# The residual's reload issued ahead of the second norm's gains, one semaphore for each of its tiles, and the last two attention copies split between two engines

### Which function is being tuned?

```python
def hybrid_layer(h, ...):                       # h: 16 meta tokens and 1024 tokens, each of 1024 float32
    u = rmsnorm(h, norm1_g)
    proj = u @ w_in
    ...
    o_sb = stick_breaking_attention(q, k, v)    # 8 heads of 64
    o_sb = group_rmsnorm(o_sb, sb_norm_g, 8)
    o_hg = hgrn2_chunkwise(...)                 # 4 heads of 128
    o_hg = group_rmsnorm(o_hg, hg_norm_g, 4) * silu(hg_g)
    mix = concatenate([o_sb, o_hg], -1) @ w_out
    h = h + mix                                 # the residual
    u2 = rmsnorm(h, norm2_g)
    return h + (silu(u2 @ w_gate) * (u2 @ w_up)) @ w_down
# then a last rmsnorm with final_norm_g; the meta tokens are dropped
```

### What does the change do?

GpSimd's queue waits for `av_evac` first and issues the eight tiles of the reload, and only then waits for `s_mixed` and issues the load of the gains. Each tile of the reload has a semaphore of its own; VectorE waits for the tile that it adds onto next, in the first column chunk, where it waited for all eight ahead of the first addition. In the attention, VectorE instead of ScalarE makes the second copy of the last two of the 56 pieces.

```diff
--- before.py
+++ after.py
@@ -314,7 +314,8 @@
         s_inv, s_wide, s_spread = signal("s_inv"), signal("s_wide"), signal("s_spread")
         s_mixed = signal("s_mixed")
         m_hi, m_lo = signal("m_hi"), signal("m_lo")
-        x_back, gain2, gain3 = signal("x_back"), signal("gain2"), signal("gain3")
+        x_back = [signal(f"x_back{t}") for t in range(TT)]
+        gain2, gain3 = signal("gain2"), signal("gain3")
         o_proj, o_add = signal("o_proj"), signal("o_add")
         came = {c: signal(f"w{c}_came") for c in "gud"}
         high = {c: signal(f"w{c}_high") for c in "gud"}
@@ -864,7 +865,7 @@
 
 
         NP = len(PIECES)
-        SCALAR_COPIES = 3 * PER_PAIR
+        SCALAR_COPIES = range(3 * PER_PAIR, NP - 2)
 
         def filling(n):
 
@@ -1050,7 +1051,7 @@
                 w = P * len(tiles_of(n))
                 act.wait_ge(t_done.sem, t_done.done(2 * n + 1))
                 nc.scalar.activation(probs_t[:, 0, 0:w], bank(4, w), ACT.Copy).then_inc(pt_first.sem, 1)
-                if n >= SCALAR_COPIES:
+                if n in SCALAR_COPIES:
                     act.wait_ge(t_done.sem, t_done.done(2 * n + 2))
                     nc.scalar.activation(probs_t[:, 1, 0:w], bank(6, w), ACT.Copy).then_inc(pt_second.sem, 1)
                 if n in SUMS_AT:
@@ -1094,7 +1095,7 @@
                 w = P * len(tiles_of(n))
                 if n in SPREAD_AT:
                     head_norm_finish(dve, SPREAD_AT[n], bank(7))
-                if n < SCALAR_COPIES:
+                if n not in SCALAR_COPIES:
                     dve.wait_ge(t_done.sem, t_done.done(2 * n + 2))
                     nc.vector.tensor_copy(probs_t[:, 1, 0:w], bank(6, w)).then_inc(pt_second.sem, 1)
                 if n - 1 in SUMS_AT:
@@ -1190,11 +1191,11 @@
                 for h in LEVELS[1:]:
                     last = nc.gpsimd.memset(fac[h][:], 1.0)
                 last.then_inc(fills.sem, 1)
+                pool.wait_ge(av_evac.sem, av_evac.done(8))
+                for t in range(TT):
+                    pool.dma_start(h_res[:, t, :], x2[t * P:(t + 1) * P, :]).then_inc(x_back[t].sem, 16)
                 pool.wait_ge(s_mixed.sem, s_mixed.done(8))
                 pool.dma_start(gain[:], norm2_g[0:1, :].to_broadcast([P, D])).then_inc(gain2.sem, 16)
-                pool.wait_ge(av_evac.sem, av_evac.done(8))
-                for t in range(TT):
-                    pool.dma_start(h_res[:, t, :], x2[t * P:(t + 1) * P, :]).then_inc(x_back.sem, 16)
                 pool.wait_ge(n2.normed.sem, n2.normed.done(TT))
                 pool.dma_start(gain[:], final_g.rearrange("(a n) -> a n", a=1).to_broadcast([P, D]))\
                     .then_inc(gain3.sem, 16)
@@ -1342,6 +1343,8 @@
 
                 def add(c, t):
 
+                    if c == 0:
+                        dve.wait_ge(x_back[t].sem, 16)
                     dve.wait_ge(o_proj.sem, o_proj.done(TT * c + t + 1))
                     h = h_res[:, t, c * CW:(c + 1) * CW]
                     nc.vector.tensor_tensor(h, h, bank(out_bank(c, t), CW), ALU.add).then_inc(o_add.sem, 1)
@@ -1351,7 +1354,6 @@
                     hi_, lo_ = slot or ffn_slot(c)
                     nc.vector.tensor_tensor(lo_, w_raw[:], hi_.bitcast(F32), ALU.subtract).then_inc(low[c].sem, 1)
 
-                dve.wait_ge(x_back.sem, 16 * TT)
                 for c in range(4):
                     for t in range(TT):
                         add(c, t)
```

### What does the profiler show before the change?

The page is one execution under the profiler, slowest core; times in us unless marked ns, Lnnn a source line. Parts: engine busy times, 40 slices in busy tenths (PEclk is TensorE's granted clock), DMA queues, the critical chain, the costliest instruction groups (busy, mean ns, idle before and its releaser), DMA issues.

```text
span 1487.8 us, 19810 instructions
## 1 busy us (share of the span) xinstructions
PE 1424.9 (96%) x8220; PEld 1215.2 (82%) x8220; DVE 739.1 (50%) x1178; ACT 440.2 (30%) x770; POOL 20.5 (1%) x48
## 2 busy tenths in 40 slices
PE   5999999999899999769999999999999999999998
PEld 5898989899667777559997888888888888888886
DVE  5466666753676565832362344352524335252437
ACT  6323232221566455930252111120111111111113
POOL 3000000000000000010000000000000000000000
PEclk8999999999999999999999999999999999999999
DMA  5211111011001000031111020110202011020202
GB/s 186 57 29 29 29 29 29 29 29 29 1 29 29 2 29 1 29 126 59 58 43 57 29 85 29 57 57 28 85 0 85 28 56 56 28 85 0 85 0 113
DMA packets 61190, 68.71 MB, mean 46 GB/s; under 512 B 1584, under 2 KB 54832, under 8 KB 61120
## 3 DMA queue, kind: packets, MB, share of 16 engines
q1 hardware_dynamic: 59408, 61.94, 13.1%
q0 software_dynamic: 1712, 5.78, 1.1%
HBM read 63.51 MB, written 4.19 MB: 46 GB/s over the span
## 4 chain that ended last, share of the span: by engine, by line
PE 92%; ACT 4%; DVE 2%; issue 1%; DMA 1%; POOL 0%; ACTq 0%; DVEq 0%; POOLq 0%
PE ps L267 18%; PE ps L268 18%; PE ps L269 18%; PE ps L1538 16%; PE ps L545 3%; PE ps L932 3%; PE ps L913 2%; PE ps L279 2%; PE ps L281 2%; PE ps L280 2%; PE ps L897 2%; PE ps L383 1%; DMA h_res<-in_x_dram 1%; ACT bv L502 1%; PE ps L967 1%
## 5 line engine op out<-in xcount | busy, mean ns | idle before, releaser
L267 PE MATMUL ps<-a_hi,w_hi 128*128 128x512 f32 (+2 forms) x960 | 356.6, 371 | 8.5 <-DVE a_lo L375 2.9
L268 PE MATMUL ps<-a_lo,w_hi 128*128 128x512 f32 (+2 forms) x960 | 349.5, 364 | 0.0
L269 PE MATMUL ps<-a_hi,w_lo 128*128 128x512 f32 (+2 forms) x960 | 349.2, 364 | 0.0
L267 PEld LDWEIGHTS ps<-a_hi,w_hi 128*128 128x128 f32 x960 | 181.6, 189 | 33.3 <-DVE a_lo L375 3.3
L269 PEld LDWEIGHTS ps<-a_hi,w_lo 128*128 128x128 f32 x960 | 181.1, 189 | 23.2
L268 PEld LDWEIGHTS ps<-a_lo,w_hi 128*128 128x128 f32 x960 | 181.6, 189 | 22.0
L1382 DVE TENSOR_TENSOR silu<-silu,ps 128x512 f32<-128x512 f32 x44 | 30.2, 687 | 320.1 <-ACT silu L1268 320.1
L1394 DVE TENSOR_TENSOR h_res<-h_res,ps 128x512 f32<-128x512 f32 x176 | 116.0, 684 | 47.9 <-PE ps L1538 47.7
L1268 ACT ACTIVATE silu<-ps 128x512 f32<-128x512 f32 x44 | 26.3, 597 | 338.4 <-PE ps L269 338.4
L267 PE MATMUL ps<-a_hi,d_hi 128*128 128x512 f32 x320 | 124.5, 389 | 0.0
L268 PE MATMUL ps<-a_lo,d_hi 128*128 128x512 f32 x320 | 124.5, 389 | 0.0
(11 more groups left out here) (193 smaller groups left out, 2009.3 us busy)
## 6 DMA issues: line engine op xcount, KB each, us to landing
w_raw<-in_w_in_dram SPq DMA_DIRECT2D x24, 512.0 KB
w_raw<-in_w_gate_dram SPq DMA_DIRECT2D x11, 1024.0 KB, 5.3
w_raw<-in_w_up_dram SPq DMA_DIRECT2D x11, 1024.0 KB, 5.4
w_raw<-in_w_down_dram SPq DMA_DIRECT2D x11, 1024.0 KB, 4.9
mixed<-in_x_dram SPq DMA_DIRECT2D x8, 512.0 KB, 7.3
w_raw<-in_w_out_dram SPq DMA_DIRECT2D x4, 1024.0 KB
h_res<-in_x_dram POOLq DMA_DIRECT2D x8, 512.0 KB, 8.0
out_dram<-h_sq SPq DMA_DIRECT2D x8, 512.0 KB, 2.6
```

Of the source, the lines that this page charges most:

```text
L267: nc.tensor.matmul(psum, wh, ah, start=k == 0, stop=False)
L268: nc.tensor.matmul(psum, wh, al, start=False, stop=False)
L269: last = nc.tensor.matmul(psum, wl, ah, start=False, stop=k == KT - 1)
```

### How long did it take before?

| | |
|---|---|
| time, median of 3 | 1490.07 us (1488.98 to 1490.54) |
| the profiled execution | 1489.79 us, its span 1487.8 us |
| TensorE (PE) busy | 1424.9 us, 96% of the span |
| VectorE (DVE) busy | 739.1 us, 50% |
| ScalarE (ACT) busy | 440.2 us, 30% |
| mean granted clock of TensorE | 0.99 |
| chain that ended last | PE 92%, ACT 4%, DVE 2%, issue 1%, DMA 1% |

### What happened to the run time?

Faster: a run takes 0.92% less time than it did.

| | before | after |
|---|---|---|
| time, median of 6 | 1489.98 us (1488.52 to 1492.78) | 1476.41 us (1475.68 to 1477.14) |
| span of the profiled execution | 1487.8 us | 1474.9 us |
| PE busy | 1424.9 us | 1422.5 us |

The kernel is faster by 13.6 us; the ratio is 0.9908, with a 95% interval from 0.9895 to 0.9921. TensorE's busy time falls by 2.4 us although it does the same matmuls, as fewer of them run at a low clock.

The account below looks back on a forecast made before the run. TensorE was taken as the limit, except for one hole in the output projection. Hole 10.75 us, clock 2.3 us and copies 0.1 us summed to 13.1 us, from 1490.07 to 1477.0 us, range 1474.5 to 1480.0 us.

Parts of the forecast that it names:

- The whole hole goes: Output projection, four banks full: TensorE's standstill from 660.40 to 671.15 us was expected to vanish entirely, giving 10.75 us.
- The clock comes back with the hole: Matmuls right behind the hole: 4.62 us at clock 0.50 would run at full speed, giving back half, 2.3 us.
- Everything behind is shifted as a whole: After the output projection: all later work moves earlier as a whole, as TensorE limits it.
- All tiles in by about 661: Reload of the residual: let go at 646.65 us, all eight tiles should have landed by about 661 us.
- The first tile between 652 and 658: Reload of the residual: the first tile, at 5.4 to 10.6 us, should land between 652 and 658 us.
- Moving the gains costs nothing: Load of the gains, put behind the reload: no cost, since they are wanted only in the fourth column chunk.
- The copies give 0.1 us: Second copies of the last attention pieces, on VectorE: at most twice 0.39 us, counted as 0.1 us.
- The way to a slower kernel, a clock cut later: Without the hole's rest, clock cut 2% over the remaining 815 us, costing 16 us, for 1493.3 us; slower 0.02.

### Why was the prediction right, and where it missed a little?

The main cause: before, the reload of the residual stood in GpSimd's queue behind a wait for the last attention norm, which it has no need of, and VectorE waited for all eight tiles ahead of its first addition. So TensorE, its four banks full, stood still for 10.75 us. With the change it doesn't stand still at all: in the trace after, it is busy in 15.50 of the 15.50 us that follow the filling of the banks. The kernel went from 1489.98 to 1476.41 us, where 1477.0 us had been forecast.

- **The whole hole goes: right.** The argument was that the reload could leave when the attention result is copied out, so that its first tile is there before TensorE asks for a bank. After, the first issue is at 647.05 us, and the first addition starts at 656.88 us, right behind VectorE's earlier work and with no wait for a transfer. That is 3.6 us before the banks are full at 660.50. The head start was 9.3 us (647.05 against 656.31), a little under the 9.7 us expected, as the issue came 0.3 us after the copy had ended.
- **The clock comes back with the hole: right.** Half of the 4.62 us at a clock of 0.50 was expected, 2.3 us. Before, the projection takes 92.79 us from its first matmul to the first transposes of the second norm (646.89 to 739.68), after it 79.76 us (647.01 to 726.77): 13.03 us less, 10.75 of them the hole and 2.28 the faster matmuls. The two ends in the trace before:

```profile
646.89 0.36 PE ps L279
...
739.68 0.87 PE ps L383 x8
```

A run apart bears it out: with the reload moved forward and nothing else, the hole was 1.13 us, 9.62 us shorter than before, the clock behind it 1.00, and the projection 11.6 us shorter, 2.0 us more than the hole; that kernel was 11.9 us faster (ratio 0.9926, 0.9910 to 0.9943). The Trainium skill (TensorE: Matmul & The Clock Gate, in What's actually happening) says of this clock that "the default state is throttled, and activity releases the throttle". The trace before agrees: behind 10.75 us in which TensorE was busy for 0.01 us the clock was 0.50, the 1.2 GHz level, and after the change, with no gap, it is 1.00 there.
- **Everything behind is shifted as a whole: right.** From the first transposes of the second norm to the end of the profiled execution it is 748.1 us before and 748.1 us after. So the two profiled executions differ by the 13.03 us of the projection less 0.12 us by which it began later, 12.9 us. The medians differ by 13.6 us; the 0.7 us between the two lie within the spread of the runs before (1488.52 to 1492.78 us).
- **All tiles in by about 661: right, as far as the trace tells** (the last issue at 650.7 us and the longest time to landing, 10.5 us, make 661.2). **The first tile between 652 and 658: mis-sized.** The times to landing before, 5.4 to 10.6 us, were taken over, but before, the gains' load went ahead of the tiles on the same queue. Without it in front the shortest time was 3.8 us after the change and 3.9 us in the run where only the gains' load was moved behind the reload; with it in front and a semaphore for each tile it was 5.4 us again. So a tile can have been in at about 651. It changed nothing, since the addition waited for other work. In 658 to 660 us after the change the DMA engines were busy throughout (share 1.02) and moved 414 GB/s. The Trainium skill (DMA: Bandwidth & Descriptors, Specifications) puts the ceiling of the fabric at 435 GB/s, and the trace agrees: its 414 stay under that.
- **Moving the gains costs nothing: right.** Their load was issued at 655.75 us before and at 655.86 us after, since the norm sets that time in both, and they are first used at 724.5 us.
- **The copies give 0.1 us: mis-sized, they give nothing and can cost.** The bound, twice 0.39 us, was itself too low, as the last piece's copy stands in the chain before with 0.49 us (from 644.01 us on), but neither came off. With the two copies on VectorE and nothing else changed the kernel took 1490.03 us beside 1489.12 us before (ratio 1.0009, 0.9999 to 1.0019), and from the last turning matmuls to the projection it was 3.87 us beside 3.85. Before, the matmuls that the second copy reads ended at 641.51 us and ScalarE started that copy at 641.60, so only 0.09 us of the chain's 0.39 us was a wait for ScalarE; and VectorE takes 0.56 us for the copy where ScalarE took 0.48. At the piece before the last, TensorE even waited 1.39 us in that run's profiled execution where it had waited 0.72, as VectorE had other work in front of the copy. With the whole change it waited 0.74 us: TensorE came there later, and VectorE had just become free.
- **The way to a slower kernel, a clock cut later: didn't come.** The mean granted clock of the profiled execution is 0.993, against 0.990 before, and no run of the change shows less than 0.993.

What the prediction didn't say is that the two parts, the earlier issue and the semaphore for each tile, largely do the same work. The early issue alone gave 11.9 us, the semaphores alone 10.0 us (ratio 0.9936, 0.9920 to 0.9953), and both together, with the copies, 13.6 us (ratio 0.9908, 0.9895 to 0.9921; 12.7 us against the runs before that the two parts were timed beside), not 21.9. With the early issue alone, the wait for all eight tiles ended at 659.80 us, 0.56 us after TensorE had run out of banks. With the semaphores alone, the reload left as late as before, but the first addition could begin 5.40 us after the issue, and TensorE needs just that one tile to go on. In each case a hole of 1 to 2 us was left (1.13 and 1.89 us), and with both parts there was none. Of the late issue, the wait for the norm was the larger part and not the gains' transfer: with the gains moved behind the reload but the wait for the norm kept, the hole was still 9.69 us and the kernel took 1488.12 us.

Open is what decides whether the clock falls behind a short hole. In the profiled execution with the semaphores alone it was 0.62 behind a hole of 1.89 us, and with the early issue alone 1.00 behind 1.13 us. That the length alone doesn't decide it is shown by a wait that all six kernels share, in the last part below.

### What carries over to other kernels?

Look in an in-order queue for a transfer that stands behind a wait that isn't its own: its earliest time is when its own buffer comes free, here 9.3 us earlier (647.05 against 656.31 us). Where TensorE waits for the first tile of a reload, a semaphore for each tile can close most of the hole even when the issue is late (here from 10.75 to 1.89 us), so size the two remedies together, as their gains need not add. A copy that the chain shows behind its twin is worth less than its share of the chain where its own input came just before it started, and moving it costs time where the other engine still has work in front.

### What did the runs show of the hardware that wasn't expected?

The same wait can bring the granted clock down in one execution and leave it up in another. About 16 us ahead of the projection, where none of the kernels differs from the one before, TensorE waits 2.44 to 2.45 us for VectorE in each of the six profiled executions. Here it is before, and with the early issue alone:

```profile
631.70 2.05 PE L967 MATMUL ps<-ident,gain 128*128 128x128 f32 x8 [2.44 <-DVE gain L984]
```

```profile
631.38 1.13 PE L967 MATMUL ps<-ident,gain 128*128 128x128 f32 x8 [2.45 <-DVE gain L984]
```

The eight matmuls behind it took 1.13 us with the early issue alone and with the copies alone, where the clock from 631 to 635 us was 1.00. They took 2.04 to 2.05 us in the other four, where the clock from 631 to 635 us was 0.50 to 0.57. So the length of the wait doesn't decide it. In two of these four (the semaphores alone, and the gains behind the reload with the norm's wait kept) the clock stayed low until about 638 us, and fell once more at the start of the projection: its first 4.4 us ran at 0.62 and 0.61, where the other four had 1.00, and its first group took 4.4 us instead of 2.9. TensorE had been busy for half of the time ahead of it (2.82 of 5.64 us, and 2.98 of 5.81 us), just as in the kernel before (2.81 of 5.64 us), and the wait right in front of the projection was 1.38 us in all six. What makes the difference stays open.
